# Projecting the first two token blocks of a hybrid attention layer from one interleaved list

**Profiler page.** The page is one execution under the profiler, slowest core; times in us unless marked ns, Lnnn a source line. Parts: engine busy times, 40 slices in busy tenths (PEclk is TensorE's granted clock), DMA queues, the critical chain, the costliest instruction groups (busy, mean ns, idle before and its releaser), DMA issues.

```text
span 987.7 us, 23444 instructions; the slowest of 8 cores (961.0 to 987.7 us)
## 1 busy us (share of the span) xinstructions
PE 803.3 (81%) x7405; PEld 433.6 (44%) x7456; DVE 646.2 (65%) x782; ACT 632.3 (64%) x950; POOL 360.2 (36%) x266
## 2 busy tenths in 40 slices
PE   1976798999999999999975677776667877797997
PEld 1432343443433444344443455554455655542443
DVE  2662394876949587694936478887667887832333
ACT  3762676677677667766769777888997988700000
POOL 3551164473635547373724442233441111200000
PEclk9987899999999999999989687888898989998999
DMA  9999575382634537147168896543777658079997
GB/s 178 164 203 163 119 129 138 90 176 61 159 112 118 152 92 170 44 91 178 56 182 218 176 230 164 134 132 89 194 197 190 168 148 203 3 216 303 301 308 235
DMA packets 188583, 157.64 MB, mean 160 GB/s; under 512 B 121008, under 2 KB 165040, under 8 KB 187952
## 3 DMA queue, kind: packets, MB, share of 16 engines
q1 hardware_dynamic: 156224, 116.24, 49.7%
q0 software_dynamic: 16208, 13.11, 8.4%
q10 hardware_dynamic: 16032, 26.78, 8.2%
HBM read 109.42 MB, written 48.23 MB: 160 GB/s over the span
## 4 chain that ended last, share of the span: by engine, by line
PE 41%; issue 15%; ACT 14%; DMA 14%; DVE 10%; POOL 3%; ACTq 1%; SPq 1%; DVEq 1%; POOLq 0%
PE pj_ps L252 18%; ACT Pb L830 6%; PE st_ps L1050 5%; PE ol_ps L1050 5%; DMA w<-w_in 4%; DMA MTs<-Mx 4%; PE ol_ps L765 4%; PE pj_ps L272 3%; DMA GTs<-g 3%; DVE tot L886 2%; PE st_ps L704 2%; PE rot_ps L264 2%; DVE tb L419 2%; ACT junk L308 2%; DVE Pb L866 2%
## 5 line engine op out<-in xcount | busy, mean ns | idle before, releaser
L252 PE MATMUL pj_ps<-xsT,w 128*128 128x512 bf16 x1314 | 312.4, 390 | 14.1 <-DVE vst L434 8.6
L830 ACT ACTIVATE Pb<-st_ps 128x1024 bf16<-128x1024 f32 (+1 forms) x236 | 226.4, 1012 | 38.8 <-PE st_ps L704 37.6
L481 POOL TENSOR_TENSOR tc<-ta,tb 128x512 f32<-128x512 f32 x104 | 136.7, 1317 | 215.2 <-DVE tb L419 215.2
L765 PE MATMUL ol_ps<-Pb,V 128*64 128x128 bf16 (+1 forms) x1616 | 155.0, 253 | 66.8 <-DVE M L896 38.0
L252 PEld LDWEIGHTS pj_ps<-xsT,w 128*128 128x128 bf16 x1344 | 130.9, 100 | 175.5 <-issue 32.5
L411 DVE SCALAR_TENSOR_TENSOR ta<-pj_ps,gv,cosb 128x512 f32<-128x512 f32 x104 | 77.0, 741 | 116.5 <-ACT qc L329 116.2
L765 PE MATMUL ol_ps<-Pb,ones_sb 128*64 128x128 bf16 (+1 forms) x1616 | 151.8, 249 | 0.0
L765 PEld LDWEIGHTS ol_ps<-Pb,V 128*64 128x64 bf16 x1616 | 97.9, 120 | 108.5 <-issue 103.0
L866 DVE TENSOR_TENSOR Pb<-Pb,mask_b 128x1024 bf16<-128x1024 bf16 (+1 forms) x172 | 115.8, 693 | 40.3 <-ACT Pb L830 39.7
L426 DVE TENSOR_TENSOR o<-tc,rinv 128x512 bf16<-128x512 f32 x104 | 132.8, 1289 | 5.7 <-DMA QTs<-o 5.7
L704 PE MATMUL st_ps<-Qc,Kc 64*128 64x128 bf16 (+1 forms) x1616 | 108.4, 252 | 34.5 <-ACT Pb L830 30.1
(11 more groups left out here) (51 smaller groups left out, 884.0 us busy)
## 6 DMA issues: line engine op xcount, KB each, us to landing
x<-x SPq DMA_DIRECT2D x128, 128.0 KB, 4.8
out<-acc ACTq DMA_DIRECT2D x128, 128.0 KB, 4.3
xt<-x SPq DMA_DIRECT2D x120, 128.0 KB, 4.0
QTs<-o SPq DMA_DIRECT2D x64, 128.0 KB, 3.9
GTs<-g ACTq DMA_DIRECT2D x64, 128.0 KB, 3.7
Qc<-QTs SPq DMA_DIRECT2D x16, 512.0 KB, 7.4
Gc<-GTs SPq DMA_DIRECT2D x16, 512.0 KB, 5.8
w<-w_in POOLq DMA_DIRECT2D x13, 512.0 KB, 27.1
```

Source lines behind the costliest of these rows:

```text
L252: i = e.matmul(pj(g)[:], lhsT=w16[:, dc, col:col + 128], rhs=xsT[n % 2][:, dc, :], start=(dc == 0), stop=(dc == 7))
L481: e.tensor_tensor(out=tc[cs][:], in0=ta[cs][:], in1=tb[cs][:], op=ALU.add).then_inc(s_tc, 1)
L765: i = e.matmul(at(ol[p, t, :]), lhsT=ones_sb[:] if t else v[h], rhs=pb[:, h, col:col + width], start=begin, stop=J.last and col + width == ...
L830: e.activation(out=Pb[k % NP][:, :, J.col0:], in_=st_ps[k % 2][:, :, J.col0:], func=AF.Exp).then_inc(s_exp, 1)
```

**Starting point.**

| | before |
|---|---|
| median of 3 runs | 997.54 us (989.53 to 998.58) |
| profiled execution | 989.29 us, span of its slowest core (core 2) 987.7 us |
| spans of the 8 cores | 961.0 to 987.7 us |
| busy share of the span | PE 81%, PEld 44%, DVE 65%, ACT 64%, POOL 36% |
| mean DMA rate over the span | 160 GB/s |
| 60 to 75 us, 75 to 90 us, 105 to 120 us | granted TensorE clock 0.77, 0.70, 0.77 |
| 20 to 60 us, 120 to 150 us | granted TensorE clock 1.00 |

**Computes.**

```python
D_MODEL, BATCH, SEQ, HEAD_DIM = 1024, 8, 4096, 64
IN_SPLITS = (512, 128, 128, 512, 512, 512, 512, 512)   # q_a k_a v_a g_a q_b k_b v_b g_b

hdn = rmsnorm(x, norm_gain)
proj = einsum("bsd,de->bse", hdn, w_in)                 # w_in is 1024 x 3328
q_a, k_a, v_a, g_a, q_b, k_b, v_b, g_b = split(proj, ...)
q_a, k_a, q_b, k_b = (rope(rmsnorm(t, gain_t), pos) for t in (q_a, k_a, q_b, k_b))   # per head
o_a = banded_attention(q_a, k_a, v_a, 127, sinks) * silu(g_a)
o_b = dilated_attention(q_b, k_b, v_b) * silu(g_b)      # (window, dilation): (128,1) (512,4) (2048,16)
out = x + concat(o_a, o_b) @ w_out
```

**Modification.** The groups of blocks 0 and 1 become one interleaved list: a chunk, value tile or gate of block 0 and the same one of block 1 stand near each other, and the blocks of weights are loaded in the order of this list. Blocks 2 to 7 keep their list. Block 1's x is loaded at the start, and turned over by TensorE in four groups of the list ("turn"; each writes one of the four PSUM buffers, and VectorE and ScalarE copy two each to `xsT`). There are three `xsT` buffers instead of two, and four buffers for value tiles on their way to DRAM instead of two. The places at which each engine does the later steps of a chunk come from a function (`chunks_beside`), since chunks of two blocks now alternate; block 2's x is turned over by the transposing DMA near the end of the merged list.

```diff
-WCOLS = [512, 0, 1792, 256, 1280, 2048, 1536, 2304, 2560, 768, 1024, 2816, 3072]
+WCOLS = [512, 0, 1792, 768, 256, 1280, 1024, 2304, 2560, 2048, 2816, 1536, 3072]
...
+def make_groups():
+    groups = []
+    add = lambda n, kind, *which: groups.extend((n, kind, i) for i in which)
+    add(0, "qk", 0, 1, 2)
+    for j in range(4):
+        add(0, "qk", 3 + j)
+        add(1, "turn", j)
+        if j < 2:
+            add(0, "gate", j)
+    add(1, "qk", 0, 1, 2)
+    add(1, "gate", 0, 1)
+    add(1, "qk", 3, 4)
+    add(0, "qk", 7)
+    add(1, "qk", 5, 6)
+    add(0, "qk", 8)
+    add(1, "qk", 7, 8)
+    for n in range(2):
+        add(n, "gate", 2, 3)
+    for i in range(2):
+        add(i, "va", 0)
+        add(0, "vb", 2 * i)
+        add(0, "qk", 9 + i)
+        add(0, "vb", 2 * i + 1)
+        add(1, "qk", 9 + i)
+    for n in range(2):
+        add(n, "gate", 4, 5)
+    for i in range(2):
+        add(1, "vb", 2 * i)
+        add(0, "qk", 11 + i)
+        add(1, "vb", 2 * i + 1)
+        add(1, "qk", 11 + i)
+    for n in range(2):
+        add(n, "gate", 6, 7)
+    for n in range(2, NTB):
+        for i in range(NQK):
+            add(n, "qk", i)
+            if i in V_AFTER:
+                add(n, "vb", V_AFTER[i])
+        add(n, "va", 0)
+        add(n, "gate", *range(8))
+    return groups
+
+
+GROUPS = make_groups()
+NG = len(GROUPS)
+
+of_kind = lambda kind: [(_n, _i) for _n, _kind, _i in GROUPS if _kind == kind]
+CHUNKS, VTILES, GATES = of_kind("qk"), of_kind("vb"), of_kind("gate")
+CHAIN, VTILE, GATED = ({_x: _k for _k, _x in enumerate(_list)} for _list in (CHUNKS, VTILES, GATES))
+TURNED = {_i: _g for _g, (_n, _kind, _i) in enumerate(GROUPS) if _kind == "turn"}
+
+GEND = [1 + max(_g for _g in range(NG) if GROUPS[_g][0] == _n) for _n in range(NTB)]
+
+FIRST_CHUNK = [0, 0] + [_n * NQK for _n in range(2, NTB)]
+LAST_CHUNKS = [2 * NQK - 1] + [(_n + 1) * NQK - 1 for _n in range(2, NTB)]
+
+
+def chunks_beside(lag):
+
+    beside, left = [], []
+    for n, kind, i in GROUPS:
+        now = []
+        if kind == "qk":
+            left.append(CHAIN[n, i])
+            now = left[:-lag]
+        elif kind == "gate":
+            now = left
+        left = left[len(now):]
+        beside.append(now)
+    return beside
...
-NXT, NCH, NSO, NSG, NPJ, NKP = 4, 5, 6, 4, 4, 2
+NXT, NXB, NCH, NSO, NSG, NVS, NPJ, NKP = 4, 3, 5, 6, 4, 4, 4, 2
...
+        elif kind == "turn":
+            e.wait_ge(s_x1s if i % 2 else s_x1v, i // 2 + 1)
...
+        elif n == 1:
+            e.wait_ge(s_x1v, 2)
+            e.wait_ge(s_x1s, 2)
...
+    def wait_turned(e, n):
+
+        e.wait_ge(d_xsT[n % NXB], 64 * len(range(n, 1, -NXB)))
...
+        def turn_x(g, j):
+            wait_pj_free(e, g)
+            e.wait_ge(s_xs16, 4 + j + 1)
+            for c in range(8):
+                i = e.transpose(out=tr_ps[g % NPJ][:, c, :], in_=xs16[j][:, c * 128:(c + 1) * 128], identity=ident_sb[:])
...
+        def keep_second(g, j):
+            e.wait_ge(s_pj, g + 1)
+            e.activation(out=xsT[1][:, :, j * 128:(j + 1) * 128], in_=tr_ps[g % NPJ][:], func=AF.Copy).then_inc(s_x1s, 1)
...
+        beside = chunks_beside(2)
         for g, (n, kind, i) in enumerate(GROUPS):
+            if kind == "qk" and i == 0 and 1 < n < NTB - 1:
+                rms(4 * (n + 1), 4 * (n + 2))
+            for k in beside[g]:
+                inverse_norm(k)
             if kind == "qk":
-                if i == (12 if n == 0 else 0) and n + 1 < NTB:
-                    rms(4 * (n + 1), 4 * (n + 2))
-                if i >= 2:
-                    inverse_norm(n, i - 2)
                 square_and_copy(n, g, i)
-                if n == 0 and 8 <= i < 12:
-                    squares(i - 4)
+                p = position(n, i)
+                if n < 2 and 1 <= p < 5:
+
+                    squares(4 + p - 1)
+                    rms(4 + p - 1, 4 + p)
+                if n < 2 and 16 <= p < 20:
+
+                    squares(8 + p - 16)
+                if n < 2 and p == 20:
+                    rms(8, 12)
+            elif kind == "turn" and i % 2:
+                keep_second(g, i)
             elif kind == "gate":
-                if i == 0:
-                    inverse_norm(n, NQK - 2)
-                    inverse_norm(n, NQK - 1)
-                gate(n, g, i)
-                if i >= 1:
-                    store_gate(n, i - 1)
-                if i == 7:
-                    store_gate(n, 7)
-                if n + 2 < NTB and i >= 4:
+                x = GATED[n, i]
+                gate(g, x)
+                if x:
+                    store_gate(x - 1)
+                if n < 2 and i >= 6:
+
+                    squares(12 + 2 * n + i - 6)
+                elif 1 < n < NTB - 2 and i >= 4:
                     squares(4 * (n + 2) + i - 4)
+        store_gate(len(GATES) - 1)
...
+                elif k < 12:
+                    e.wait_ge(s_pj, TURNED[k - 8] + 1)
                 else:
-                    e.wait_ge(d_xsT[(k // 4 - 1) % 2], 64 * (k // 8))
+                    wait_turned(e, k // 4 - 1)
...
+        beside = chunks_beside(3)
         for g, (n, kind, i) in enumerate(GROUPS):
-            after_chunk = g and GROUPS[g - 1][1] == "qk"
             if kind == "vb":
                 copy_vb(n, g, i)
-                if n == 0:
-                    scale_x(4 + i)
-            if after_chunk:
-                rotate_sin(n, GROUPS[g - 1][2])
+            elif kind == "va":
+                copy_va(n, g)
+            elif kind == "turn" and i % 2 == 0:
+                keep_second(g, i)
+            if g and GROUPS[g - 1][1] == "qk":
+                rotate_sin(CHAIN[GROUPS[g - 1][0], GROUPS[g - 1][2]])
             if kind == "qk":
                 rotate_cos(n, g, i)
-                if i >= 3:
-                    normalise(n, i - 3)
-                if 0 < n < NTB - 1 and i in (1, 3, 5, 7):
+            for k in beside[g]:
+                normalise(k)
+            if kind == "qk":
+                p = position(n, i)
+                if n < 2 and 2 <= p < 6:
+                    scale_x(4 + p - 2)
+                elif n < 2 and 20 <= p < 24:
+                    scale_x(8 + p - 20)
+                elif 1 < n < NTB - 1 and i in (1, 3, 5, 7):
                     scale_x(4 * (n + 1) + i // 2)
-            elif kind == "va":
-                copy_va(n, g)
-            elif kind == "gate" and i == 0:
-                for x in range(NQK - 3, NQK):
-                    normalise(n, x)
...
-            if b == 1:
-
-                e.wait_ge(d_xt[1], 64)
+            if b < 2:
+
+                e.wait_ge(d_xt[b], 64)
             e.dma_start(out=w16[:, :, c:c + 256], in_=w_view[:, :, c:c + 256]).then_inc(d_w[b], 16)
...
+        e.wait_ge(d_xt[1], 64)
         load_tables(0)
-        for n, kind, i in GROUPS:
+        for k in range(4, 8):
+            load_x(k)
+        load_tables(1)
+        beside = chunks_beside(5)
+        for g, (n, kind, i) in enumerate(GROUPS):
+            if kind == "qk" and i == 0 and 1 < n < NTB - 1:
+                load_tables(n + 1)
+            for k in beside[g]:
+                store_qk(k)
             if kind == "qk":
-                if i == (6 if n == 0 else 0) and n + 1 < NTB:
-                    load_tables(n + 1)
-                if i >= 5:
-                    store_qk(n, i - 5)
-                if n == 0 and 3 <= i < 7:
-
-                    e.wait_ge(d_w[2 + i - 3], 16)
-                    load_x(4 + i - 3)
-                if 0 < n < NTB - 1 and i in (3, 5, 7, 9):
+                p = position(n, i)
+                if n < 2 and 12 <= p < 16:
+
+                    load_x(8 + p - 12)
+                if n < 2 and 21 <= p < 25:
+                    turn_x(8 + p - 21)
+                    load_x(12 + p - 21)
+                if n == 1 and i == NQK - 1:
+                    load_tables(2)
+                if 1 < n < NTB - 1 and i in (3, 5, 7, 9):
                     turn_x(4 * (n + 1) + (i - 3) // 2)
                     if n + 2 < NTB:
                         load_x(4 * (n + 2) + (i - 3) // 2)
             elif kind == "vb":
                 store_vb(n, i)
-                if n == 0:
-                    turn_x(4 + i)
-                    load_x(8 + i)
             elif kind == "va":
                 store_va(n)
-            elif kind == "gate":
-                if i == 0:
-                    for x in range(NQK - 5, NQK):
-                        store_qk(n, x)
-                    if n == NTB - 2:
-                        load_first_pair()
+            elif kind == "gate" and i == 0 and n == NTB - 2:
+                load_first_pair()
```

More of the change, by code:

```diff
@@ L152, in projection_buffers @@
         junk16=sb("junk16", [128, D], BF16), ss=sb("ss", [128, 32], F32), rstd=sb("rstd", [128, 32], F32),
-        xsT=[sb(f"xsT{i}", [128, 8, TB], BF16) for i in range(2)],
+        xsT=[sb(f"xsT{i}", [128, 8, TB], BF16) for i in range(NXB)],
```

(102 more changed lines are left out.)

**Forecast.** TensorE's first two blocks, 137 us of work, were to cost two later blocks, 112 us, plus 4 us turns, 5 us table changes and 4 us late weights: 125 us, 12 less. Predicted 985 us, range 970 to 999.

**After the run.** Slower: a run takes 0.59% more time than it did.

| | before | changed |
|---|---|---|
| median, 20 runs each | 991.10 us | 998.35 us |
| ratio of changed to before, 95% interval | | 1.0059 (1.0036 to 1.0083) |
| profiled execution: spans of the cores | 961.0 to 987.7 us | 971.4 to 997.8 us |
| va group of block 2, mean of the cores | 200.4 us | 217.9 us |
| va group of block 7, mean of the cores | 481.1 us | 492.1 us |

A forecast was written before the change was run, and what follows sets the result against it.

The forecast's parts named there:

- two blocks charged at 125 us against 137 us: Blocks 0 and 1 on TensorE: 112 us as two later blocks plus 4, 5 and 4 us, 12 us less than 137.
- The 137 us: TensorE's work on the first two blocks before the change, from 25.9 us to near 163 us.
- the start was charged 4 us: Start of the kernel: loading block 1's x earlier delays the first weights, charged 4 us.
- each block of weights serves twice the work: Merged list: weights taking 27 us to land feed both blocks, so TensorE should no longer run ahead of its data.
- The table changes: ScalarE in the merged list: gates in six bursts instead of two, about 10 us at 1.28 us each, half charged, 5 us.
- What follows block 1 should keep its length: Everything after block 1 was to keep its length and move as a whole.
- The strongest way to slower: Table changes, late gate stores and weights stall in-order queues, block 2's x comes late: 25 us more, 1010 us; slower 0.07.

**Why the prediction was wrong.**

The prediction was 985 us, that is 12 us less than a kernel before of 997.5 us, the median of the 3 runs known then; over 20 runs the kernel before takes 991.1 us. The changed kernel takes 998.35 us and is 0.59% slower, where more than 1% faster was held likeliest (0.58) and a change within 1% was given 0.35. That 998.35 us lies inside the stated range of 970 to 999 us is luck: it does so by the high median of those 3 runs and by a gain that was not forecast (below).

**The main cause.** Three of the four transposes of block 2's x stood in SyncE's in-order queue behind two stores of keys that GpSimd had not yet reordered. On the slowest core the x was scaled by 152.7 us, the last transpose was issued at 169.5 us, and TensorE stood 16.8 us before block 2 (14.5 us in the mean of the eight cores). The stores were asked for too early because SyncE empties its list of stores at every gate, and the merged list has gates between chunks. With only this emptying taken out, the stand was 1.5 us, block 2's va group (its 32 small matmuls for v, a mark of where the block is) came at 199.2 us in place of 217.9 us, and the ratio to the kernel before went from 1.006 to 0.989. The same wait also stood behind smaller stands in the merged list: the store of va came late by it and held VectorE and then TensorE for 2.0 us. With the preparation of block 2's x moved eight chunks earlier instead, the stand went elsewhere (ScalarE waited 8.9 us for x whose load was behind a store of keys) and the kernel took 1000.3 us. The Trainium skill, "DMA: Bandwidth & Descriptors", section "Anatomy of one DMA — SWDGE (gpsimd) path", says that a wait on a semaphore happens on the issuing sequencer, before the transfer is sent off. The trace agrees, here for SyncE's queue: SyncE issued nothing for 14.8 us, from 137.5 to 152.3 us, with x tiles ready behind it.

**The step that failed first: two blocks charged at 125 us against 137 us, a gain of 12 us.** It priced engines and weights and no queue of stores, which was thereby put at nothing. In the changed kernel TensorE took 138.6 us for the merged list (mean of the eight cores) and then stood 14.5 us. But even with the emptying taken out the list took 132.3 us, the stand 1.6 us, and the merged list gained about 1 us (block 2's va group at 199.2 us against 200.4 us before). Two terms were mis-sized. The 137 us came from the slowest core of the profiled run, where the va group of block 1 started at 147.0 us; the mean of the eight cores was 143.2 us, so that the two blocks took about 134 us there. And the start was charged 4 us: with the emptying taken out, TensorE waited 9.1 us for the second block of weights on the slowest core, 7.4 us in the mean. Asking for these weights ahead of block 1's x as well turned that wait into another: on the slowest core ScalarE waited 6.2 us for x, TensorE 6.9 us for ScalarE, and block 2's va group came only 1.1 us earlier. At the start, then, it is not enough that each block of weights serves twice the work, since the second block's x has to arrive too. The list still took 128.8 us with both put right; which term the last 4 us belong to was not tried.

**The table changes.** Expected were about eight more changes of ScalarE's table, 10 us of ScalarE, half of them on the path. The trace shows 12 in the first 180 us against 5 in the first 170 us before, at 1283 ns each, so 9.0 us more. What share of this was on the path was not tried.

**"What follows block 1 should keep its length" failed too, on the other side.** The diff also moves the store of a block's last gate from the seam of two blocks to the next block's first gate. Blocks 3 to 7 took 54.9 us each in place of 56.1 us. Put back in the changed kernel, this store brought 56.6 us per block and a ratio of 1.0176; moved alone in the kernel before, it gave 54.7 us per block and 0.9890 (0.9831 to 0.9950). At the seam this store held ScalarE for about 0.6 us, since ScalarE waits for its own last gate before it can ask for the store, and so made TensorE's stand there about 0.6 us longer, and in the 12 us behind it the granted clock was 0.86 at 22 of the 32 seams between blocks 2 and 6 of the eight cores; with the store moved it was 1.00 at all 32. So this part gives about 1.1% by itself, the merged list with its queue put right gives nothing that these runs can tell from zero, and the stores asked for too early cost about 1.6% (1.0059 against 0.9894). Together they come to about the measured 0.6%.

**What was right.** The strongest way to slower named block 2's x, turned near the end of the stretch and late, together with stalls of in-order queues. That is what occurred, and its price, 25 us more than charged for all of it, is near the 29.5 us by which block 2's va group missed the forecast (217.9 us against 200.4 less 12). The reason given was another one, though: it named table changes, late gate stores and late weights, and the transposes stood behind stores of keys. What was missed is that the emptying at gates, in the diff, made this the likely case, and that a gain elsewhere would hide a part of it.

**What to carry to other kernels.**

When a list of work is reordered, check for each in-order queue what its entries wait for and what stands behind them, not only what engines have to do: a store placed "up to here" can ask for the output of an engine that runs several steps behind, and every load behind it pays. If a stand vanishes and the time stays, look for it at the next engine before trusting the fix. A change of several parts is priced part by part, seams included: here a moved store of 128 KB was worth more than the reordering. The gain forecast for the front was read off the slowest core of one execution, and in the mean over all cores there was less to gain.

**What was not expected of the hardware.**

Moving one store, which shortened a stand of TensorE by 0.6 us, kept its clock up at every seam looked at. At the four seams between blocks 2 and 6, on all eight cores, TensorE stood 1.66 to 2.38 us in the kernel before, and the granted clock behind it was 0.86 at 22 of the 32 seams and 1.00 at ten. With the store of the last gate moved, and nothing else, it stood 1.06 to 1.21 us at 30 of the 32, 1.65 and 1.69 us at the other two, and the clock was 1.00 at all. In the kernel before a block with the lower clock behind its seam took 57.6 to 58.3 us from va group to va group, one without 55.9 to 56.6 us, and with the store moved blocks 3 to 6 took 55.3 to 55.9 us.

Two seams on the slowest cores show that the stand alone did not decide the clock. In the kernel before, TensorE stood 1.66 us at one, and its granted clock was 0.86 in the 12 us from 340 us on; with the store moved it stood 1.69 us at one, with a clock of 1.00. The next chunk's eight matmuls show the two levels (timelines, kernel before and then with the store moved): 3.04 us, mostly at 1.2 GHz, against 1.89 us at 2.4 GHz.

```profile
342.53 0.38 PE L260 MATMUL ms_ps<-sq,bones_sb 128*128 128x512 bf16 x1 [1.66 <-ACT sq L325]
343.11 0.38 PE L264 MATMUL rot_ps<-qc,rmat_sb 128*128 128x512 bf16 x1 [0.20 <-ACT qc L329]
343.34 3.04 PE L252 MATMUL pj_ps<-xsT,w 128*128 128x512 bf16 x8
```

```profile
334.36 0.38 PE L260 MATMUL ms_ps<-sq,bones_sb 128*128 128x512 bf16 x1 [1.69 <-ACT sq L325]
334.94 0.38 PE L264 MATMUL rot_ps<-qc,rmat_sb 128*128 128x512 bf16 x1 [0.20 <-ACT qc L329]
335.17 1.89 PE L252 MATMUL pj_ps<-xsT,w 128*128 128x512 bf16 x8
```

At the other three seams of these cores the stand was 1.66, 1.69 and 2.03 us before and 1.06, 1.06 and 1.21 us with the store moved. Why nearly equal stands ended at different clocks stays open.
